# Differential attention in an encoder trunk: the four score tiles of a head in one run, the key projection in another bank, the root of a head in two parts and in the next head

### Which function is being tuned?

```python
def _diff_attention(x, positions, rel_table, w_qkv, lam_params, subln_g, w_out, lambda_init):
    q, k, v = jnp.split(x @ w_qkv, [qk_dim, 2 * qk_dim], axis=-1)
    q = q.reshape(B, S, B_HEADS, 2, B_HEAD_DIM) * (B_HEAD_DIM ** -0.5)
    ...
        logits = jnp.einsum('bqhjd,bkhjd->bhjqk', qb, k).astype(jnp.float32)
        ...
        probs = jax.nn.softmax(logits + bias[:, :, None], axis=-1)
        attn = probs[:, :, 0] - lam * probs[:, :, 1]
        return jnp.einsum('bhqk,bkhe->bqhe', attn.astype(v.dtype), v)
    ...
    of = of * lax.rsqrt(jnp.mean(jnp.square(of), axis=-1, keepdims=True) + LN_EPS)
    of = of * subln_g.astype(jnp.float32) * (1.0 - lambda_init)
    return of.astype(x.dtype).reshape(B, S, B_HEADS * B_V_DIM) @ w_out
```

### What was edited?

TensorE: in each pass the whole query projection of head h + 2 now stands before the scores, the four score tiles of head h + 1 follow one another, then come the first three of eight parts of the key projection, the four value products, the other five parts, and `mean_square` last. Banks: the key projection moves from bank 2 to bank 3, the scores of tiles 2 and 3 (of every head but the first) go to banks 5, 6, 0 and 2, the squares to bank 4. ScalarE and VectorE follow the new order; `root` is cut into `log` and `root`, and both run in the next pass, on either side of the query's high part; VectorE's `values(h - 1)` follows there too. GpSimd makes the whole low part of a weight unit ahead of the four `shares`. In the diff below, changes of the last two heads and of the value projections are left out.

```diff
         def query_key_bank(c):
-            return bank[2 * c]
+            return bank[3 * c]
-        def score_bank(t, j):
+        def score_bank(h, t, j):
-            return bank[(1, 4)[j] if t % 2 else 2 + j]
+            if h == 0:
+                return bank[(1, 4)[j] if t % 2 else 2 + j]
+            return bank[((2, 3), (1, 4), (5, 6), (0, 2))[t][j]]
...
-        def square_bank(h):
+        def square_bank():
-            return bank[0 if h < H - 2 else 4]
+            return bank[4]
...
-            def root(h):
+            def log(h):
                 act_e.preload_act_table_set("natural_log")
                 act_e.wait_ge(ms_mm, h + 1)
                 if h >= 1:
                     act_e.wait_ge(o_done, h)
-                act_e.activation(o_rs[:, :], square_bank(h)[:, :], ACT.Ln, bias=eps_col[:, 0:1]).then_inc(ln_done, 1)
+                act_e.activation(o_rs[:, :], square_bank()[:, :], ACT.Ln, bias=eps_col[:, 0:1]).then_inc(ln_done, 1)
+
+            def root(h):
                 act_e.wait_ge(ln_done, h + 1)
                 act_e.activation(o_rs[:, :], o_rs[:, :], ACT.Exp, scale=-0.5).then_inc(rs_o_done, 1)
...
                 probs_hi(h, 2)
                 probs_hi(h, 3)
-                exps(h + 1, 0)
-                exps(h + 1, 1)
-                exps(h + 1, 2)
+                if h:
+                    log(h - 1)
+                query_key(h + 2, 0)
+                if h:
+                    root(h - 1)
+                for t in range(TB):
+                    exps(h + 1, t)
                 squares(h)
-                query_key(h + 2, 0)
-                exps(h + 1, 3)
-                root(h)
                 query_key(h + 2, 1)
...
             for h in range(H - 2):
                 query_key(h + 1, 1)
-                probs_lo(h, 0)
-                probs_lo(h, 1)
-                probs_lo(h, 2)
+                for k in range(TB):
+                    probs_lo(h, k)
+                query_key(h + 2, 0)
                 scored(h + 1, 0)
-                probs_lo(h, 3)
                 scored(h + 1, 1)
+                if h:
+                    values(h - 1)
+                scored(h + 1, 2)
                 weighed(h + 1, 0)
+                scored(h + 1, 3)
                 weighed(h + 1, 1)
-                scored(h + 1, 2)
                 mixed(h + 1, 0)
-                scored(h + 1, 3)
                 mixed(h + 1, 1)
                 weighed(h + 1, 2)
-                square_lo(h)
-                query_key(h + 2, 0)
                 mixed(h + 1, 2)
                 weighed(h + 1, 3)
                 mixed(h + 1, 3)
-                values(h)
+                square_lo(h)
...
                     elif c == 1:
-                        pe.wait_ge(sc_done, 2 * TB * (h - 1) + 5)
-                    elif h < 3:
+                        pe.wait_ge(sc_done, 2 * TB * (h - 1) + (6 if h == 1 else 2))
+                    else:
                         pe.wait_ge(qk_lo_done, 2 * h - 1)
-                    else:
-                        pe.wait_ge(ln_done, h - 2)
+                        if h >= 3:
+                            pe.wait_ge(sc_done, 2 * TB * (h - 1))
...
+                if t == 1 and h >= 2:
+                    pe.wait_ge(ln_done, h - 1)
+                if t == 2 and h:
+                    pe.wait_ge(at_lo_done, TB * h)
                 for j in range(2):
-                    n = 2 * TB * h + 2 * t + j
-                    if n >= 4:
-                        pe.wait_ge(sc_done, n - 3)
+                    if h == 0 and t >= 2:
+                        pe.wait_ge(sc_done, 2 * t + j - 3)
+                    elif t == 3 and j == 0:
+                        if h < H - 1:
+                            pe.wait_ge(qk_lo_done, 2 * h + 3)
+                        else:
+                            pe.wait_ge(bv_lo_done, TB + 3)
+                    elif t == 3:
+                        pe.wait_ge(sc_done, 2 * TB * h + 1)
...
             def mean_square(h):
                 pe.wait_ge(sq_lo_done, h + 1)
-                if h < H - 2:
-                    pe.wait_ge(qk_lo_done, 2 * h + 5)
-                else:
-                    pe.wait_ge(sc_done, 2 * TB * H)
-                if h == H - 1:
+                pe.wait_ge(sc_done, 2 * TB * (h + 1) + 4 if h < H - 2 else 2 * TB * H)
+                if h:
                     pe.wait_ge(ln_done, h)
...
                 project(h + 2, 0, range(0, 3))
                 turn_probs(h, 2)
                 turn_probs(h, 3)
-                scores(h + 1, 0)
-                scores(h + 1, 1)
-                project(h + 2, 0, range(3, 6))
-                values(h, 0)
-                values(h, 1)
-                scores(h + 1, 2)
-                scores(h + 1, 3)
-                values(h, 2)
-                values(h, 3)
-                project(h + 2, 0, range(6, KD))
-                project(h + 2, 1, range(0, 4))
+                project(h + 2, 0, range(3, KD))
+                for t in range(TB):
+                    scores(h + 1, t)
+                project(h + 2, 1, range(0, 3))
+                for k in range(TB):
+                    values(h, k)
+                project(h + 2, 1, range(3, KD))
                 mean_square(h)
-                project(h + 2, 1, range(4, KD))
...
             for h in range(1, H):
                 u = U_QK1 + h + 1
-                piece(u, 0)
-                piece(u, 1)
-                shares(h, 0)
-                piece(u, 2)
-                shares(h, 1)
-                if h == H - 1:
-                    piece(u, 3)
-                shares(h, 2)
-                if h < H - 1:
-                    piece(u, 3)
-                shares(h, 3)
+                weights(u)
+                for t in range(TB):
+                    shares(h, t)
```

More of the change, by code:

```diff
@@ L256, in query_key_bank @@
         def query_key_bank(c):
-            return bank[2 * c]
-        def score_bank(t, j):
-            return bank[(1, 4)[j] if t % 2 else 2 + j]
+            return bank[3 * c]
[3 more added lines that the diff above has]
+            return bank[((2, 3), (1, 4), (5, 6), (0, 2))[t][j]]
         def pair_bank(n):
-            return bank[5 + n - TB if n < TB + 2 else 0]
-        def square_bank(h):
-            return bank[0 if h < H - 2 else 4]
+            return bank[5 + n - TB if n < TB + 2 else 3 * (n - TB - 2)]
+        def square_bank():
+            return bank[4]
         def squares_of(h):
@@ L722, in _ @@
             probs_hi(h, 3)
+            log(h - 1)
+            values_hi(TB + 2)
+            root(h - 1)
             exps(h + 1, 0)
-            values_hi(TB + 2)
             exps(h + 1, 1)
@@ L740, in _ @@
             squares(h)
+            log(h)
             root(h)
@@ L1119, in scored @@
                     dve.wait_ge(sc_mm, 2 * TB * h + 2 * t + j + 1)
-                    dve.tensor_tensor_reduce(prob[:, t, j, :], score_bank(t, j)[:, :], bias_sb[:, t, :], -1.0, 3.0e38,
+                    dve.tensor_tensor_reduce(prob[:, t, j, :], score_bank(h, t, j)[:, :], bias_sb[:, t, :], -1.0, 3.0e38,
                                              ALU.add, ALU.min, nmax[:, t, j:j + 1]).then_inc(sc_done, 1)
@@ L1195, in _ @@
                 mixed(h + 1, 3)
-                values(h)
+                square_lo(h)
             h = H - 2
             query_key(h + 1, 1)
-            probs_lo(h, 0)
-            probs_lo(h, 1)
-            probs_lo(h, 2)
+            for k in range(TB):
+                probs_lo(h, k)
+            values_lo(TB + 2)
             scored(h + 1, 0)
-            probs_lo(h, 3)
             scored(h + 1, 1)
+            values(h - 1)
+            scored(h + 1, 2)
             weighed(h + 1, 0)
-            values_lo(TB + 2)
+            scored(h + 1, 3)
             weighed(h + 1, 1)
-            scored(h + 1, 2)
             mixed(h + 1, 0)
-            scored(h + 1, 3)
             stationary(o_t, S_BO, 0)
@@ L1592, in project @@
                     if h == 0:
-                        pe.wait_ge(bv_lo_done, 2 * c + 1)
+                        pe.wait_ge(bv_lo_done, 3 * c + 1)
                     elif c == 1:
-                        pe.wait_ge(sc_done, 2 * TB * (h - 1) + 5)
-                    elif h < 3:
+                        pe.wait_ge(sc_done, 2 * TB * (h - 1) + (6 if h == 1 else 2))
+                    else:
                         pe.wait_ge(qk_lo_done, 2 * h - 1)
-                    else:
-                        pe.wait_ge(ln_done, h - 2)
+                        if h >= 3:
+                            pe.wait_ge(sc_done, 2 * TB * (h - 1))
                 ins = blocks(query_key_bank(c), u, c, 2 * P, 0, S, frees, ks)
@@ L1612, in value_pair @@
                         pe.wait_ge(qk_lo_done, 2 * H - 1)
-                        pe.wait_ge(ln_done, H - 2)
+                        pe.wait_ge(sc_done, 2 * TB * (H - 1))
                 if t == 2 and u == U_V67:
-                    pe.wait_ge(bv_lo_done, TB + 3)
+                    pe.wait_ge(sc_done, 2 * TB * (H - 1) + 2)
```

(46 more changed lines are left out.)

### What did one profiled run look like?

How to read it: one execution, slowest core, us unless ns; L and a number is a source line. 1 busy time by engine, 2 the same in 40 slices (tenths; PEclk the granted TensorE clock), 3 DMA queues, 4 the chain that set the end, 5 groups by cost and what they waited for, 6 DMA issues and landing times.

```text
span 1276.4 us, 15650 instructions
## 1 busy us (share of the span) xinstructions
PE 1266.2 (99%) x6091; PEld 1055.6 (83%) x6091; DVE 650.0 (51%) x890; ACT 459.3 (36%) x553; POOL 165.0 (13%) x159
## 2 busy tenths in 40 slices
PE   9999999999999999999999999999999999999997
PEld 7888888889888888888888877788988888888886
DVE  3637877356343434432372777775743334343346
ACT  3422333322232323322314588775143222232230
POOL 3001100040000000000224444453100000000001
PEclk9999999999999999999999999999999999999999
DMA  8434554250433232223522334334032323322221
GB/s 263 148 99 117 177 169 148 89 194 1 132 98 99 81 101 83 99 97 99 184 75 72 99 108 124 91 108 166 33 99 99 99 99 99 99 99 100 95 102 66
DMA packets 104653, 140.64 MB, mean 110 GB/s; under 512 B 9441, under 2 KB 81465, under 8 KB 104353
## 3 DMA queue, kind: packets, MB, share of 16 engines
q1 hardware_dynamic: 95024, 127.81, 31.1%
q0 software_dynamic: 9440, 12.11, 2.9%
q10 hardware_dynamic: 144, 0.13, 0.0%
HBM read 137.85 MB, written 10.52 MB: 116 GB/s over the span
## 4 chain that ended last, share of the span: by engine, by line
PE 98%; DVE 1%; ACT 0%; DMA 0%; issue 0%; POOL 0%; DVEq 0%; SPq 0%; POOLq 0%
PE bank L1259 31%; PE bank L1263 31%; PE bank L1262 31%; PE bank L1650 1%; PE bank L1504 1%; PE bank L1269 1%; PE bank L1402 1%; PE bank L1507 0%; DMA w_raw<-in_a_w_in_dram 0%; PE bank L1393 0%; DVE prob L1137 0%; DVE w_lo L873 0%; PE bank L1680 0%; PE bank L1679 0%; ACT w_hi L514 0%
## 5 line engine op out<-in xcount | busy, mean ns | idle before, releaser
L1259 PE MATMUL bank<-xt_hi,w_hi 128*128 128x512 f32 (+1 forms) x1008 | 380.8, 378 | 0.0
L1263 PE MATMUL bank<-xt_hi,w_lo 128*128 128x512 f32 (+1 forms) x1008 | 378.8, 376 | 0.0
L1262 PE MATMUL bank<-xt_lo,w_hi 128*128 128x512 f32 (+1 forms) x1008 | 378.7, 376 | 0.0
L763 DVE TENSOR_TENSOR w_lo<-w_raw,w_hi 128x2048 fp32r<-128x2048 f32 x79 | 180.8, 2289 | 184.6 <-ACT w_hi L468 158.3
L1259 PEld LDWEIGHTS bank<-xt_hi,w_hi 128*128 128x128 f32 x1008 | 189.7, 188 | 36.6 <-issue 3.0
L1263 PEld LDWEIGHTS bank<-xt_hi,w_lo 128*128 128x128 f32 x1008 | 189.7, 188 | 34.6
L1262 PEld LDWEIGHTS bank<-xt_lo,w_hi 128*128 128x128 f32 x1008 | 189.8, 188 | 33.6
L468 ACT CAST w_hi<-w_raw 128x2048 fp32r<-128x2048 f32 x53 | 101.3, 1913 | 185.6 <-PE bank L1259 184.6
L1259 PE MATMUL bank<-w_hi,s_hi 128*128 128x512 f32 x416 | 162.1, 390 | 0.0
L1262 PE MATMUL bank<-w_lo,s_hi 128*128 128x512 f32 x416 | 161.8, 389 | 0.0
L1263 PE MATMUL bank<-w_hi,s_lo 128*128 128x512 f32 x416 | 161.8, 389 | 0.0
(11 more groups left out here) (209 smaller groups left out, 1488.3 us busy)
## 6 DMA issues: line engine op xcount, KB each, us to landing
w_raw<-in_f_w_in_dram SPq DMA_DIRECT2D x44, 1024.0 KB, 5.1
w_raw<-in_f_w_down_dram SPq DMA_DIRECT2D x22, 1024.0 KB, 4.8
w_raw<-in_a_w_in_dram SPq DMA_DIRECT2D x14, 1024.0 KB, 6.8
bias_by_query_key<-bias_by_distance POOLq DMA_DIRECT2D x8, 1024.0 KB, 16.0
w_raw<-in_a_w_out_dram SPq DMA_DIRECT2D x8, 1024.0 KB, 7.0
w_raw<-in_b_w_qkv_dram SPq DMA_DIRECT2D x16, 512.0 KB, 4.8
bias_sb<-bias_by_query_key SPq DMA_DIRECT2D x32, 256.0 KB, 2.6
w_raw<-in_b_w_qkv_dram SPq DMA_DIRECT2D x4, 1024.0 KB, 5.3
```

Of the source, the lines that this page charges most:

```text
L763: dve.tensor_tensor(lo_of(u), w_raw[:, u % 2, :], hi_of(u), ALU.subtract).then_inc(w_lo_done, 1)
L1259: ins = pe.matmul(o, a_hi, b_hi, start=start, stop=False)
L1262: pe.matmul(o, a_hi, b_lo, start=False, stop=False)
L1263: return pe.matmul(o, a_lo, b_hi, start=False, stop=stop)
```

### How fast was the old version?

| what | value |
|---|---|
| median of 3 runs | 1277.54 us |
| the profiled execution, own time | 1278.11 us |
| its span in the trace | 1276.4 us |
| TensorE matmul busy | 1266.2 us (99%) |
| TensorE weight load busy | 1055.6 us (83%) |
| VectorE busy | 650.0 us (51%) |
| ScalarE busy | 459.3 us (36%) |
| GpSimd busy | 165.0 us (13%) |
| mean granted TensorE clock | 0.998 of full speed |
| 730 to 820 us, inside the heads: VectorE, ScalarE, GpSimd busy | 69.7, 75.2, 37.1 of 90 us |

### What happened to the run time?

Slower: a run takes 1.0% more time than it did.

| what | before | after |
|---|---|---|
| median | 1277.67 us (4 runs) | 1290.55 us (4 runs, 1290.27 to 1290.88) |
| ratio after to before | | 1.0101, 95% interval 1.0089 to 1.0114 |
| the profiled execution, own time and span | 1278.11 and 1276.4 us | 1290.81 and 1289.1 us |
| first transpose of head 0 to first transpose of head 7 | 139.66 us | 153.40 us |
| one pass of the loop (a head) | 19.49 us | 21.23 us; the first 20.57 us, one 22.85 us |

The kernel became 12.9 us slower, 1.0%. First the page of the kernel after: busy time of the engines, and the chain of work that ended last.

The account below looks back on a forecast made before the run. The prediction took TensorE to bound the kernel, 99% of the span being matmuls. Waits less saved switches, 9 + 1.2 - 0.5 = 9.7 us, gave 1287 us, 0.75% slower, between 1281 and 1291 us.

Parts of the forecast that it names:

- saves 0.4 us of TensorE's own time in each head: TensorE, per head: scoring in one run takes away three switches of matmul kind, 0.4 us, 3 us over seven heads.
- the squares' low part, last in its program: VectorE, per head: some 10.9 us of work from the query's high part at 8.05 us to the squares mean_square awaits.
- one long step for a switch of matmul kind: TensorE: going from one kind of matmul to another costs a step of 0.34 us in place of 0.23 us.
- a third behind the transposes: TensorE, per head: besides two switches around the scores, one after the transposes goes too; 0.4 us estimated for all.
- a wait of 2.2 us: TensorE before mean_square: key projection ends at 18.5 us, squares ready at 20.7; less 0.4 saved, a head costs 1.8 more.
- three waits for GpSimd cost 1.8 us: VectorE's last mixes: reciprocal to mix takes 0.98 us through GpSimd, some 0.6 us of it waiting; three such make 1.8.
- five heads so, the first of the loop 1.2, the last two save 0.5: 9 + 1.2 - 0.5 = 9.7 us: Sum over heads: five cost 1.8 us more each, the loop's first 1.2, the last two save 0.5; 9.7 us slower.

### Why was the prediction right in direction and mechanism, and a quarter short in size?

The change put the four score tiles of a head into one run on TensorE; it was forecast that this saves 0.4 us of TensorE's own time in each head, but that VectorE then gets all four tiles late and the squares' low part, last in its program, keeps the matmul of the mean square waiting. The forecast was 1287 us (1281 to 1291 us); measured were 1290.55 us against 1277.67 us.

**The main cause, as forecast.** Grouping the scores made VectorE late. The mean-square matmul waited for VectorE's low part of the squares in each of the six heads of the loop, up to 1.89 us each, 10.5 us in total; before the change TensorE did not wait there. A pass of the loop grew from 19.49 to 21.23 us. With GpSimd's scalings cut to 8 of 512 columns (the rest stays unscaled), VectorE's reciprocals and squares earlier in its program, and the output of one head moved one tile earlier, and TensorE's order as changed, these waits were gone and the kernel took 1275.09 us. Two halves make the wait, and each was taken away alone: GpSimd (its result waited for twice, and the mixes stretched beside its scalings) by the small scalings, with the squares left last: a pass of 19.95 us, 1280.96 us. And VectorE's order (reciprocals one mix earlier, squares ahead of the last mix), with full scalings: a pass of 20.07 us, 1281.39 us. Against the 19.10 us of a pass without waits, the 2.13 us lost are 1.28 us that go with GpSimd and 1.16 us that go with the order; they overlap.

**The gain on TensorE, right in its sum, by luck in its parts.** The forecast took one long step for a switch of matmul kind (0.34 us in place of 0.23 us, so 0.11 us) and let two such switches go and a third behind the transposes, estimated at 0.4 us a head; 0.39 us were measured once nothing waited. In the trace a switch costs two long steps, 0.20 to 0.23 us, and only two are gone: one out of the scores, and one into them, the one behind the transposes. A price half too low and a switch too many made up for each other. The stage of the heads (first transpose of head 0 to first transpose of head 7) took 137.02 us then, 2.6 us less than before.

**The times inside a head, right.** Squares ready 20.7 us into the pass, TensorE there at 18.5 us, a wait of 2.2 us: measured 20.5, 18.7 and 1.99 us. The step to this, that three waits for GpSimd cost 1.8 us, came near in its sum (1.6 us measured) and was wrong in its parts: there are two waits (0.58 and 0.57 us), and the third part, 0.42 us, is contention with a scaling, two mixes in 1.82 us in place of 1.40 us. A run that took only the waits away (reciprocals earlier, squares last) took 1285.21 us, since more mixes then met a scaling and took 1.16 us each.

**The step that was mis-sized: "five heads so, the first of the loop 1.2, the last two save 0.5: 9 + 1.2 - 0.5 = 9.7 us".** The stage of the heads grew by 13.7 us, of which the forecast had 9 + 1.2 us less what the last heads save. Five heads at 1.74 us make 8.7 us (9 forecast), the first head 1.1 us (1.2 forecast). The rest is two terms. The last two heads were to save 0.5 us together. The first of them took 0.7 us more (the half clock aside), and the second, which lies behind the stage, saved nothing (13.6 us from its first transpose to its mean square, before and after). In the first of them the first value product stood still for 1.6 us, since it needs PSUM bank 7, which VectorE's output of the head before had yet to be read from, and that now came behind two tiles of scores. With it one tile earlier the wait was 0.5 us. And 3.15 us are a term that the forecast did not have: after two of the six waits TensorE ran at half clock (below). That adds up: 8.7 + 1.1 + 0.7 + 3.15 = 13.7 us. The span grew by 12.7 us, 1 us less than this stage, because the traced run of the changed kernel reached the heads 1.1 us earlier (717.28 and 718.39 us); over all the traces, which have the same work ahead of the heads, this point lies between 717.1 and 718.9 us.

**The theory that fell.** That order alone makes the loss was wrong: with VectorE never idle between the query's low part and the squares, 0.70 us of waiting a head stayed. Nor was it the squares alone: without their low part the transposes waited 0.47 us a head for the last mix, and the kernel took 1279.68 us.

**What stays open.** How much the moved root adds was not run by itself. In the trace it is one operation of 0.66 us in VectorE's list of 12.45 us. A version with the scores in one run and the root where it was was not tried. Each part's price is from one traced run of each kernel; that the half clock fell in every timed run of the changed kernel is read from the mean clock alone.

### What carries over to other kernels?

Where TensorE is busy all the time, an order that saves it a few tenths is worth only as much as the other engines' lists allow: add up the list of the engine that feeds the next wait, from the event that lets it start to the event that is waited for, and compare it with TensorE's work between the same two points. Grouping one engine's work in a run groups the other engines' work too; here VectorE stood idle for 2.6 us and then could not finish in time, with less to do in all. Put an operation whose result is awaited into the gap that another engine's round trip leaves, and count the round trip and the slowing down beside it as two costs: here the squares in that gap stretched GpSimd's scaling from 0.69 to 1.24 us.

### What did the runs show of the hardware?

**Half clock after waits under 2 us.** Behind the wait at 800.96 us and the one at 845.05 us the granted clock fell to half, 1.2 in place of 2.4 GHz. View of windows of the kernel after (busy us and instructions of TensorE, weight load, VectorE, ScalarE, GpSimd; granted clock; DMA):

```profile
800.00:802.00 2.00, 1.04 (x6) 0.90 (x7) 1.51 (x3) 0.00 (x0) 0.00 (x0) 0.98 0.31 85
802.00:805.40 3.40, 3.40 (x13) 2.84 (x12) 1.38 (x2) 2.89 (x3) 0.00 (x0) 0.51 0.00 0
805.40:808.00 2.60, 2.60 (x17) 2.26 (x16) 0.67 (x2) 1.35 (x4) 2.44 (x2) 1.00 0.02 6
```

and the timeline of TensorE in it, where a step is 0.43 us in place of 0.23 us:

```profile
803.28 0.63 PE L1270 MATMUL bank<-xt_lo,w_hi 128*128 128x512 f32 x1
803.71 0.63 PE L1271 MATMUL bank<-xt_hi,w_lo 128*128 128x512 f32 x1
```

This pass took 22.85 us where its neighbours took 21.22 and 21.24 us, so 1.6 us were lost on top of a wait of 1.83 us; the second time it was 1.5 us (25.06 us against 23.52 us for the same pass in the run with small scalings). Four waits of the loop, three of them as long (1.86 to 1.89 us), were followed by no such fall. All four timed runs of the changed kernel show a mean clock of 0.996 or 0.997; all runs of the variants, whose traces show waits of at most 1.4 us in the loop, 0.998 or 0.999. The Trainium skill, "TensorE: Matmul & The Clock Gate", Part 1, says that with one core busy the clock has just these two levels and depends on how busy TensorE has been of late, and that where a change falls also depends on a phase that the kernel doesn't control; the trace agrees with two levels (0.51 and 1.00), and waits of one length that do and don't bring it fit the phase, which no run here tests.

**A mix and a scaling shut each other out.** VectorE's mix, which reads two tiles in SBUF, takes 0.75 us alone and 1.16 us when GpSimd's scaling of 512 columns starts 0.07 us ahead of it; it then ends 0.53 us behind the scaling. The scaling in turn took 1.24 us in place of 0.69 us beside the low part of the squares, in the run with the squares two mixes earlier, and ended 0.49 us behind it. VectorE's biased scores, which read PSUM and one tile in SBUF, kept their 0.68 us beside a scaling. The Trainium skill, "SBUF — State Buffer", section "SBUF: two separate sides", says that VectorE and GpSimd share a pair of ports, which whichever starts first holds for its whole instruction, and that VectorE's operations with two SBUF inputs need it against a GpSimd operation that reads SBUF. The trace agrees that one waits for the other: the mix takes 0.41 us more, the scaling 0.55 us. Which of the two waits can't be read from the recorded starts: the scaling is recorded 0.07 us ahead both times (795.36 and 795.43 us; 795.58 and 795.65 us), and once the mix is held up, once the scaling. The profile's times of GpSimd are rough, so the true order of the starts stays open.

**The price of a switch of matmul kind.** From the score matmuls of 64 rows to full ones two steps are long, 0.35 and 0.34 us in place of 0.23 us; into the scores they are 0.32 us (787.32 to 787.64) and 0.34 us (787.64 to 787.98). The forecast had read only the second of the two. The Trainium skill, "TensorEngine Tiling (Array Packing)", section "Key Properties", says that changing the tiling mode drains TensorE; it gives no time, and here a switch costs 0.20 to 0.23 us. No run here shows how much of that is the drain.
